# Expert weights: the down matrix queued ahead of gate and up from the first turn instead of from the sixteenth

### Which function is being tuned?

```python
def hier_moe(h, w_group, b_group, w_expert, b_expert, w_gate, w_up, w_down):
    '''h (T, D). Top-1 expert group, then top-2 experts inside it; gate = p_group * renormalised
    p_expert. Assignments are sorted by expert into blocks that each belong to one expert.'''
    ...
    def expert_block(args):
        xb, e = args
        return (jax.nn.silu(xb @ w_gate[e]) * (xb @ w_up[e])) @ w_down[e]

    y_buf = lax.map(expert_block, (x_buf, blk_e)).reshape(n_slots, d)
    out = jax.ops.segment_sum(y_buf.astype(f32) * w_buf[:, None], tok_buf, num_segments=n_tok + 1)
    return out[:n_tok].astype(h.dtype)
```

### What does the change do?

In turn n the loads are issued in the order down (n + 2), gate and up (n + 3), where n is in `DOWN_FIRST`, and in the order gate and up (n + 3), down (n + 2) elsewhere. `DOWN_FIRST` held the turns 16 to 27; it now holds the turns 0 to 27. Which bytes are loaded, into which buffers, and what each load waits for are the same.

```diff
-        DOWN_FIRST = range(E // 2, E - 4)
+        DOWN_FIRST = range(E - 4)
```

### What does the profiler show before the change?

How to read it: one execution, slowest core, us unless ns; L and a number is a source line. 1 busy time by engine, 2 the same in 40 slices (tenths; PEclk the granted TensorE clock), 3 DMA queues, 4 the chain that set the end, 5 groups by cost and what they waited for, 6 DMA issues and landing times.

```text
span 1464.6 us, 19882 instructions
## 1 busy us (share of the span) xinstructions
PE 1406.3 (96%) x7616; PEld 979.4 (67%) x7616; DVE 891.5 (61%) x1683; ACT 542.6 (37%) x995; POOL 74.4 (5%) x87
## 2 busy tenths in 40 slices
PE   9999999999999999999999898989999999989996
PEld 7787777888888888888888677874443444433432
DVE  4976885567787658776375777382444535443445
ACT  5456874434353332344333787242011111100112
POOL 0001000000000000001000532000000000000000
PEclk9999999999999999999999999989999999999998
DMA  8313010355455247833111110868999999999994
GB/s 259 106 58 130 2 59 1 93 177 148 130 144 143 60 172 256 274 105 116 58 58 63 55 59 7 346 233 352 426 425 426 427 428 424 427 428 427 423 422 191
DMA packets 107337, 312.54 MB, mean 213 GB/s; under 512 B 13247, under 2 KB 64863, under 8 KB 91243
## 3 DMA queue, kind: packets, MB, share of 16 engines
q1 hardware_dynamic: 103987, 303.30, 54.7%
q0 software_dynamic: 2944, 7.87, 1.5%
q10 hardware_dynamic: 312, 0.10, 0.0%
HBM read 311.18 MB, written 4.25 MB: 215 GB/s over the span
## 4 chain that ended last, share of the span: by engine, by line
PE 77%; DMA 9%; DVE 5%; ACT 5%; issue 2%; SPq 1%; POOL 0%; DVEq 0%; ACTq 0%; POOLq 0%
PE bank L1610 71%; DMA arena<-in_w_up 8%; PE bank L1613 6%; ACT hTc L1567 1%; DVE weights_low L2287 1%; SPq L989 1%; ACT weights_high L1171 1%; ACT arena L1502 0%; DMA gains<-in_norm_g 0%; ACT ring L1471 0%; DMA xn<-normed_tokens,token_of_place 0%; ACT hT_high L1242 0%; DVE ring L2687 0%; DVE arena L2740 0%; DVE head_sum L2414 0%
## 5 line engine op out<-in xcount | busy, mean ns | idle before, releaser
L1610 PE MATMUL bank<-weights_high,hT_high 128*128 128x512 f32 (+2 forms) x672 | 234.4, 383 | 7.1 <-DVE hT_low L2333 3.8
L1610 PE MATMUL bank<-weights_low,hT_high 128*128 128x512 f32 (+2 forms) x528 | 199.0, 377 | 0.0
L2287 DVE TENSOR_TENSOR weights_low<-ring,weights_high 128x2048 fp32r<-128x2048 f32 (+2 forms) x59 | 131.1, 2221 | 104.7 <-ACT weights_high L1171 103.6
L1610 PE MATMUL bank<-hT_high,weights_high 128*128 128x512 f32 (+1 forms) x448 | 170.1, 380 | 1.5 <-DVE hT_low L2333 1.5
L1610 PE MATMUL bank<-hT_high,weights_low 128*128 128x512 f32 (+1 forms) x448 | 167.6, 374 | 0.0
L1610 PE MATMUL bank<-hT_low,weights_high 128*128 128x512 f32 (+1 forms) x448 | 167.6, 374 | 0.0
L1171 ACT ACTIVATE weights_high<-ring 128x2048 fp32r<-128x2048 f32 (+2 forms) x59 | 109.5, 1855 | 155.6 <-PE bank L1610 145.6
L1610 PEld LDWEIGHTS bank<-weights_high,hT_high 128*128 128x128 f32 x672 | 126.3, 188 | 31.4 <-issue 6.7
L1567 ACT ACTIVATE hTc<-bank 128x512 f32<-128x512 f32 x32 | 19.1, 597 | 285.9 <-PE bank L1610 285.9
L1610 PEld LDWEIGHTS bank<-weights_low,hT_high 128*128 128x128 f32 x528 | 99.4, 188 | 17.7 <-issue 0.2
L1610 PEld LDWEIGHTS bank<-hT_high,weights_high 128*128 128x128 f32 x448 | 84.3, 188 | 20.3 <-issue 4.0
(11 more groups left out here) (397 smaller groups left out, 2557.1 us busy)
## 6 DMA issues: line engine op xcount, KB each, us to landing
arena<-in_w_down SPq DMA_DIRECT2D x16, 2048.0 KB, 21.2
ring<-in_w_down SPq DMA_DIRECT2D x15, 2048.0 KB, 20.8
xn<-in_w_ada SPq DMA_DIRECT2D x48, 512.0 KB, 4.7
ring<-in_w_up SPq DMA_DIRECT2D x44, 512.0 KB, 5.2
arena<-in_w_gate SPq DMA_DIRECT2D x8, 2048.0 KB, 22.1
arena<-in_w_up SPq DMA_DIRECT2D x8, 2048.0 KB, 27.0
ring<-in_w_gate SPq DMA_DIRECT2D x7, 2048.0 KB, 21.0
ring<-in_w_up SPq DMA_DIRECT2D x7, 2048.0 KB, 24.9
```

The lines of the kernel that those rows point to most:

```text
L1610: return nc.tensor.matmul(o, lhsT, rhs, start=start, stop=stop)
L2287: low_ready.tick(v.tensor_tensor(part_view(w_low, key), raw_view(key), part_view(w_high, key), ALU.subtract), k)
```

### How long did it take before?

| | |
|---|---|
| median of 3 executions | 1468.08 us (1464.57 to 1471.37) |
| the profiled execution, its own time | 1466.47 us |
| its span in the profile | 1464.6 us |
| mean granted clock of TensorE | 0.994 of full speed |
| TensorE matmuls busy | 1406.3 us, 96% of the span |
| read from device memory | 311.18 MB, 215 GB/s over the span |
| slices 28 to 39 of 40 (about 990 to 1430 us) | 422 to 428 GB/s in each, DMA busy 9 tenths or more |
| before them, slices 1 to 24 | 1 to 274 GB/s |

### Faster or slower?

New time over old: 1.0064, so slower.

The changed kernel takes 1477.2 us in the median of 6 executions (1474.93 to 1478.53), against 1468.16 us (1464.57 to 1471.37) for the kernel before in 6 beside it: 9.0 us more, ratio 1.0064, interval 1.0053 to 1.0075. The profiled execution spans 1474.8 us, against 1464.6 us; the mean granted clock of TensorE is 0.994 of full speed in both. The same instructions run on TensorE, VectorE, ScalarE and GpSimd in the same order; only SyncE's loads stand in another order. One row of the table of the time before needs a correction: in slice 28 of 40 (988.6 to 1025 us) the kernel before moved 352 GB/s, not 422 to 428; the full rate holds from slice 29 on. The changed kernel moved 305 GB/s in slice 28.

A forecast was written before the change was run, and what follows sets the result against it. The prediction took the weight loads to bound the expert turns: 1468.1 us plus a 9.8 us shift from the delayed first refill gives 1477.9 us. It forecast 1477.5 us, range 1472 to 1481 us.

The forecast's parts named there:

- the loads bound the kernel in the expert turns: Expert turns, 1010 to 1424 us: weight transfers run at 425 to 426 GB/s without a gap; TensorE is nearly as slow.
- the order moves the first refill: End of turn 0: expert 3's gate and up loads start after 1003.70 instead of 992.20 us; 4.19 MB delayed, 9.8 us.
- no later turn opens a gap: Later turns: each queues 6.3 MB, 14.8 us of transfer, before the last batch drains; no further gap, no catching up.
- TensorE has buffers enough not to wait early, and meets the loads a few turns sooner,: Expert turns: deep buffers spare TensorE early waits; it meets the loads a few turns sooner, the end moving by 9.8 us.
- The strongest way to the other side: Middle turns: with unseen slack in the stream, TensorE stops waiting for late downs; end about 1465 us; no separate chance given.
- The size: Kernel end: the whole shift of 9.8 us added to 1468.1 us gives 1477.9 us; the forecast was 1477.5 us.

### Why was the prediction right?

The main cause is one hole in the stream of weight loads. In the changed kernel the DMA moves nothing from 992 to 1004 us, where the kernel before moved 12.00 x 349 GB/s = 4.19 MB, and the loads bound the end: 4.19 MB at 426 GB/s are 9.8 us, and the kernel takes 9.0 us more (1477.2 against 1468.2 us, ratio 1.0064, interval 1.0053 to 1.0075).

**That the loads bound the kernel in the expert turns** held. They run at 425 to 426 GB/s from 1010 us to 1424 us in both kernels, and the last load of up in the chain of waits lands at 1433.9 us instead of 1423.8 us. The strongest evidence is a run of the changed kernel with 4.18 MB of down loads left out and all of TensorE's work kept: 1467.6 us, against 1468.0 us for the kernel before, though the hole is still in it. The Trainium skill, in "DMA: Bandwidth & Descriptors", section "Bandwidth", gives 425 GB/s for a 16 MB load issued from GpSimd while the other core of the pair is idle; this case's stream of 1 and 2 MB loads issued from SyncE, at 425 to 426 GB/s, agrees. No slice of 37 us in any of the runs shows more than 429 GB/s, so no run shows a faster rate at which to catch up.

**That the order moves the first refill** held. SyncE issues in program order. With down first, it stands at the wait for the end of turn 0 (1004.0 us), and gate and up of expert 3, whose buffer was free in its first half from 992 us on and in its second from 996 us on, can't pass it. The Trainium skill, in the same page, section "Anatomy of one DMA — SWDGE (gpsimd) path", says that DMA engines do not wait on semaphores and that such a wait is made on the issuing sequencer before dispatch; for SyncE's loads the trace agrees, with no issue from SyncE between 975.8 and 1004.0 us and 0 GB/s from 992 to 1004 us. With down first in turn 0 alone (beside the turns 16 to 27, where it already was) the kernel took 1477.1 us against 1467.1 us, the whole loss.

**That no later turn opens a gap** held, for this order of all turns: each turn's end queues 6.3 MB, 14.8 us of transfer at 426 GB/s, and the next turn's end comes after 13.9 us in the mean (before TensorE meets the loads: 8 turns from 1016.65 to 1128.12 us in the kernel before; the longest took 14.6 us). It must not be read as "turn 0 is the only place where this can happen". With turn 0 put back and down first in turns 1 to 27, the kernel still took 8.7 us more (1475.8 against 1467.1 us): the queue then held a single down behind the first refill and ran nearly dry from 1009 to 1019 us, which cost 7.6 us of transfer. What counts is the work queued at the switch to down first. It grows by 14.77 - 13.93 = 0.84 us a turn, so switching at turn 4 cost 4.3 us, and switching at turn 10 cost nothing (ratio 1.0003, interval 0.9994 to 1.0013). The kernel before switches at turn 16, well behind that point.

**That TensorE has buffers enough not to wait early, and meets the loads a few turns sooner,** held: its first wait for weights comes 125 us after the hole, in turn 10 instead of turn 14, and the chain of waits goes into the loads at 1129 us instead of 1257 us. TensorE's waits for weights grow from 12.7 to 21.4 us. These 8.7 us are most of the same loss, seen from the other side, and not a second one: with the 4.18 MB left out they are gone (11.2 us).

**The strongest way to the other side**, that the order alone matters and earlier downs save waits in the middle turns, fell. The waits in front of downs did nearly vanish (the idle time that the profile assigns to nothing, most of which stood there, fell from 3.3 to 0.3 us), and TensorE waited for up instead (21.1 us in place of 9.4 us). In this stream, which is the bound, a wait saved at one matrix was paid at the next. In the run with down first in turn 0 alone TensorE met the loads in turn 6, at a down, and the kernel ended as late as with the full change.

**The size**: the sum of the prediction put the shift at 9.8 us (1477.9 us), and the forecast was 1477.5 us; why it lies 0.4 us below the sum isn't said. Measured are 9.0 us more, with an interval of 7.8 to 11.0 us (0.0053 and 0.0075 of 1468.2), and 1477.2 us. In the two profiled executions, counted from the end of turn 0, it is 9.9 us. The sum leaves out the time from an issue to its first bytes; the loads had it before the change as well, and it cancels.

### What carries over to other kernels?

Where a stream of loads is the bound, don't ask which load is needed first, but whether the queue ever runs dry: multiply the idle time of the DMA by the rate it had there before, and look for those bytes at the end. On a queue that issues in program order, put the load whose buffer comes free first in front as long as the queue is short; the other order is free only once the work queued is longer than the extra wait (here 6.4 us, and the 1.1 to 1.5 us from an issue to its first bytes). In this kernel a switch at turn 4 still cost 4.3 us and one at turn 10 nothing; the turns between weren't tried. An idle DMA beside a fully busy TensorE was a loss here all the same, since the loads were the bound later.

### What was not expected?

- The loss depends on where the order switches and hardly on how many turns have the new order: one turn (turn 0) 10.1 us, fifteen turns (1 to 15) 8.7 us, twelve (4 to 15) 4.3 us, six (10 to 15) 0.5 us, which is within its uncertainty.
- In the profiled execution of the run with turn 0 alone, the first 32 matmuls of the turns took 9.98 us instead of 7.11 us, with a granted clock of 0.87 in the stretch from 992 to 1004 us instead of 1.00; the stretch before it, from 980 to 992 us, had 0.70 instead of 0.78. TensorE was busy for 9.06 us of that earlier stretch there, and for 10.26 us in the changed kernel. Turn 0 ended 3.4 us later, 2.9 us of it by these matmuls, and since the stream starts at the end of turn 0 in this order, the profiled span is as much longer (1478.1 against 1474.8 us).
